# A gate product ahead of branch A's keys, and x's quarters issued between the first weight chunks

## The chip, the cores and the metric

The kernel runs on one Trainium2 chip, on all 8 of its cores (two dies, cores 0 to 3 and 4 to 7). The metric is the device time of the slowest core in microseconds (us). The median of three runs before the change is 658.16 us (657.3 to 660.46).

## What is computed

One layer of a decoder trunk with two parallel token mixers, for 256 tokens of width 2048, all in float32. The weights (about 220 MB) are read once by every core, so that no core talks to another.

```python
xn = rms_norm(x, norm_mix)
proj = xn @ w_in            # q,k,v,o,if of branch A; q,k,v of branch B; 2*D_MODEL gates
h_a = rms_norm(mlstm(qa, ka, va, if_pre)) * sigmoid(oa)
h_b = moba_attention(rms_norm(qb), rms_norm(kb), vb)
g = sigmoid(gates)
merged = g[..., :D] * (h_a @ w_branch_a) + g[..., D:] * (h_b @ w_branch_b)
x = x + merged @ w_out
x = x + square(relu(rms_norm(x) @ w_up)) @ w_down
```

## The kernel before, in words

**Who does what.** Four groups of 64 tokens times two halves of the output columns make the 8 cores. Each core projects its own 64 tokens, but the keys `kb` and `ka` of all 256 tokens, because its tokens attend to all of them.

**The weight stream.** All weights come from HBM through one ring of 14 slots in SBUF (`RING`), a slot holding a chunk of 1 MB. `SIZES` is the order of the stream and gives the number of chunks of each stage; `FIRST` and `END` are worked out from it, and `front_stream` packs the weights on the host in the same order. SyncE issues the transfers, singly for the first four chunks, then in units of two chunks (2 MB). Before each unit that would write over a slot it waits until TensorE has counted enough chunks as `used` (L318). So at most 14 chunks are landed or under way and not yet used. Ahead of the stream stand the four quarters of x (`x_rows`, 0.5 MB each) and the small tensor (L311, L313).

**TensorE.** Its order is written out by hand and consumes the stages as the stream brings them. `own_rows` (matmuls at L799) takes a chunk against the core's 64 tokens, about 2 us for a chunk. `all_rows` (L810, L813, L814) takes a key stage against 256 tokens in three float32r products of high and low parts; ScalarE (L416) makes the high part of each tile of weights and VectorE (L561) the low part, through four slots `w_parts`. It needs about 6.3 us for a chunk. `weighted_sums` (L967 to L969) takes no weights at all. The key stage `kb0` at the start is woven with `turn_x`, which transposes x quarter by quarter (L831) after `x_landed[q]`.

**The order around the change:** kb0, the input/forget gates (L879), qb, kb1, g0, qa, the transposes of kb1, **ka**, the scores of branch B (L934), g1, softmax transposes, oa, scores of branch A, `weighted_sums(0)`, vb0, transposes of branch A's weights, **g2**, `weighted_sums(1)`, vb1, g3, `weighted_sums(2)`, va, wb, wa, then `w_out`, `w_up`, `w_down` (the "back", from `w_back`).

**Gates.** The products g0, g2 and g1 all go to PSUM bank 0. ScalarE's `keep_gate(i, bank)` waits until TensorE has used the stage, then writes the sigmoid to `gates[:, i, :]` and counts `gate_kept`; TensorE waits for that count before it writes bank 0 again. `gates[:, 2, :]` holds `a_wide` until L918 has read it.

```python
def keep_gate(i, bank):
    act.wait_ge(used, END[f"g{i}"])
    act.activation(gates[:, i, :], ps[:, bank, :], ACT.Sigmoid, scale=rstd_own).then_inc(gate_kept, 1)
```

Of the kernel before, what the change touches and what calls it, by code (L numbers as in the profile page):

```python
# [27 lines left out]
M = S // P  # L28
# [4 lines left out]
N = 512  # L33
# [25 lines left out]
RING = 14  # L59
WARM = 4  # L60

SIZES = [("kb0", 4), ("qb", 8), ("kb1", 4), ("g0", 8), ("qa", 4), ("ka", 4), ("g1", 8), ("oa", 8), ("vb0", 4), ("g2", 8),
         ("vb1", 4), ("g3", 8), ("va", 8), ("wb", 8), ("wa", 8), ("out", 8 * NN), ("up", 8 * N_UP), ("down", UP_TILES // 2)]
FIRST, _at = {}, 0
for _name, _n in SIZES:
# [68 lines left out]
def build_program():  # L134
# [7 lines left out]
    with ExitStack() as ctx:  # L142
# [164 lines left out]

        @block.sync
        def _(sp):
            for i in range(4):  # L310
                sp.dma_start(x_rows[:, M * N * i:M * N * i + M * N], x_in[i]).then_inc(x_landed[i], 16)  # L311
                if i == 0:
                    sp.dma_start(small[:, :], small_in).then_inc(small_landed, 16)  # L313
            for c in range(N_CHUNKS):
                if c in UNIT_SIZE:
                    n = UNIT_SIZE[c]
                    if c + n > RING:
                        sp.wait_ge(used, c + n - RING)  # L318
                    w, at = (w_front, length_of(0, c)) if c < N_FRONT else (w_back, length_of(N_FRONT, c))
                    src = w[at:at + length_of(c, c + 1)].rearrange("(b a n) -> a b n", a=ROWS_A, b=ROWS_B)[:, :, 0:CHUNK * n]  # L320
                    if c < N_CHUNKS - 1:
                        sp.dma_start(ring[:, c % RING:c % RING + n, :].rearrange("p s n -> p (s n)"),  # L322
                                     src).then_inc(landed[c % RING], 16)
                if c == N_CHUNKS - 1:
                    for i in range(4):
                        a = LAST_PART * i
                        sp.dma_start(ring[:, c % RING, a:a + LAST_PART],
                                     src[:, :, a:a + LAST_PART]).then_inc(tail_landed[i], 16)
# [46 lines left out]
        def _(act):  # L375
# [3 lines that stand above are left out]
# [99 lines left out]
            act.wait_ge(used, END["qa"])  # L478
            act.activation(qa_rows, ps[:, 1, 0:JA * DK], ACT.Copy, scale=rstd_own).then_inc(qa_kept, 1)
            keep_kT(1, 6)  # L480
            split_weights("ka", 4, KT)
            act.wait_ge(split_used, SPLIT["ka"] + KT)
            for m in range(M):
# [30 lines left out]
                                      scale=rstd[:, m:m + 1])  # L514
            last.then_inc(w_hi_made, 1)

            keep_gate(2, 0)
            act.wait_ge(used, END["vb0"])
            keep_y(1)
            keep_gate(3, 1)  # L520
# [260 lines left out]
        def _(pe):  # L781
# [138 lines left out]
            last.then_inc(a_spread, 1)  # L920
            own_rows(FIRST["qa"], 4, 4, JA * DK, x_feat, half_of(1, 0, JA * DK))
            turn_k(1, 6)
            pe.wait_ge(q_kept, 1)
            pe.wait_ge(g_made, 1)
            all_rows("ka", 4)
# [8 lines left out]
                    last = pe.matmul(ps[T * h:T * h + T, 2 + j // 2, S * (j % 2):S * (j % 2) + S],  # L934
                                     qbT[:, j, T * h:T * h + T], kbT[:, JB * h + j, :], start=True, stop=True)
            last.then_inc(sc_made, 1)
            pe.wait_ge(gate_kept, 1)
            own_rows(FIRST["g1"], 8, 2, N, x_feat, half_of(0))
            pe.wait_ge(ka_kept, 1)
            for h in range(NA):  # L940
# [50 lines left out]
                for j in range(JA):  # L991
                    last = turn(5, JA * m + j, decay[:, j, P * m:P * m + P])
            last.then_inc(w_turned, 1)
            pe.wait_ge(gate_kept, 2)
            own_rows(FIRST["g2"], 8, 2, N, x_feat, half_of(0))
            weighted_sums(1, lambda m: pT_hi[:, m, 2:4, :], lambda m: pT_lo[:, m, 2:4, :])
            values_b(1)
            pe.wait_ge(oa_kept, 1)
# [114 lines left out]
def front_stream(w_in, w_a, w_b):  # L1113
# [10 lines left out]
    def values_b(j):  # L1124
        return packed(of_heads(VB, DH, j, JB), 8)

    parts = [packed(cols(KB, N), 4), packed(cols(QB, BLOCK), 2), packed(cols(KB + N, N), 4), gate(0), packed(cols(QA, N), 4),
             packed(cols(KA, N), 4), gate(1), packed(cols(OA, BLOCK), 2), values_b(0), values_b(1), gate(2), values_b(2),
             values_b(3), gate(3)]
    parts += [packed(of_heads(VA, DV, j, JA), 4) for j in range(JA)]  # L1130
    parts += [packed(w[:, BLOCK * n:BLOCK * n + BLOCK], 2) for w in (w_b, w_a) for n in range(NN)]
# [52 lines left out]
```

## Time and profile before

| | |
|---|---|
| median of 3 runs | 658.16 us (657.3, 658.16, 660.46) |
| profiled execution, its own time | 661.06 us |
| its span on the slowest core (core 6) | 659.5 us |
| spans of cores 0 to 3 | 656.0, 655.0, 656.6, 655.9 us |
| spans of cores 4 to 7 | 658.6, 658.8, 659.5, 658.2 us |
| moved by DMA on core 6 | 220.99 MB, mean 335 GB/s |
| busy: TensorE, VectorE, ScalarE, GpSimd | 84%, 14%, 14%, 1% |
| chain that ended last | TensorE 50%, DMA 47% |

The profile is that of the slowest core of one execution; the times on it start with the core's first instruction. A DMA share of 1.00 means that the 16 DMA engines of the core are busy all the time. The chain of waits follows the work that ended last back to the start, and the "DMA to landing" of a source line is the time from the issue of a transfer to its last byte.

### The profile page before, as it was taken

What the parts mean: (1) busy time and instruction counts of PE and PEld (TensorE: products, weight loads), DVE (VectorE), ACT (ScalarE), POOL (GpSimd) and SP (SyncE); (2) the same over time, 40 slices, a digit from 0 to 9 for tenths busy, and PEclk for the clock granted to TensorE, in tenths of its full rate; (3) what the DMA queues carried; (4) which work ended last, traced back from release to release, by engine and by line L of the source; (5) the groups of instructions that cost most, each with busy time, mean ns of one, the idle gap of its engine ahead of it and who ended that gap; (6) DMA issues with size and microseconds to landing.
All of it is one profiled execution on the core that took longest, in us unless ns stands there. A gap on an engine that the chain in (4) does not pass through costs nothing.

```text
span 659.5 us, 6781 instructions; the slowest of 8 cores (655.0 to 659.5 us)
## 1 busy us (share of the span) xinstructions
PE 552.9 (84%) x2714; PEld 276.6 (42%) x2714; DVE 95.3 (14%) x182; ACT 90.9 (14%) x194; POOL 8.9 (1%) x22
## 2 busy tenths in 40 slices
PE   3999999999999999999996876767776676777585
PEld 2783773783376584843332322222222222222122
DVE  1832421335020010101100000000000000000000
ACT  2452441524220110200000000000000000000000
POOL 0001010000000000000000000000000000000000
PEclk8888888888888898988889888898889989888899
DMA  8999999987999999999999999999999999999996
GB/s 249 342 339 335 347 342 340 338 306 275 326 348 345 343 348 342 347 335 350 347 337 351 341 345 344 345 348 344 348 345 342 346 343 341 345 347 345 338 345 221
DMA packets 17454, 220.99 MB, mean 335 GB/s; under 512 B 1936, under 2 KB 2320, under 8 KB 3344
## 3 DMA queue, kind: packets, MB, share of 16 engines
q1 hardware_dynamic: 17424, 220.57, 97.4%
q8 instruction: 22, 0.36, 0.2%
q14 instruction: 8, 0.07, 0.0%
HBM read 220.30 MB, written 0.26 MB: 334 GB/s over the span
## 4 chain that ended last, share of the span: by engine, by line
PE 50%; DMA 47%; SPq 2%; DVE 1%; issue 1%; ACT 0%; DVEq 0%; ACTq 0%
DMA ring<-w_back 45%; PE ps L799 30%; PE ps L810 4%; PE ps L813 4%; PE ps L814 4%; PE ps L967 2%; PE ps L968 2%; PE ps L969 2%; DMA ring<-w_front 2%; SPq L322 1%; PE ps L831 1%; PE ps L879 1%; PE ps L934 0%; SPq L311 0%; DVE w_parts L561 0%
## 5 line engine op out<-in xcount | busy, mean ns | idle before, releaser
L799 PE MATMUL ps<-ring,late 128*64 128x512 f32 x512 | 131.6, 659 | 56.8 <-DMA ring<-w_back 56.8
L799 PE MATMUL ps<-ring,y 128*64 128x128 f32 (+2 forms) x632 | 96.9, 464 | 26.4 <-DMA ring<-w_back 26.4
L799 PE MATMUL ps<-ring,xT_own 128*64 128x512 f32 (+1 forms) x448 | 107.3, 646 | 0.0
L799 PEld LDWEIGHTS ps<-ring,late 128*64 128x64 f32 x512 | 44.3, 150 | 138.0 <-issue 138.0
L799 PEld LDWEIGHTS ps<-ring,y 128*64 128x64 f32 x632 | 46.6, 149 | 75.4 <-issue 69.5
L799 PE MATMUL ps<-ring,x_rows 128*64 128x512 f32 x256 | 65.6, 671 | 8.2 <-DMA ring<-w_back 5.3
L799 PEld LDWEIGHTS ps<-ring,xT_own 128*64 128x64 f32 x448 | 35.5, 153 | 66.5 <-issue 63.2
L810 PE MATMUL ps<-w_parts,xh 128*128 128x512 f32 x96 | 42.6, 444 | 9.4 <-DVE w_parts L561 9.4
L799 PEld LDWEIGHTS ps<-ring,x_rows 128*64 128x64 f32 x256 | 22.5, 151 | 47.6 <-issue 47.4
L813 PE MATMUL ps<-w_parts,xh 128*128 128x512 f32 x96 | 41.9, 437 | 0.0
L814 PE MATMUL ps<-w_parts,xl 128*128 128x512 f32 x96 | 41.8, 435 | 0.0
L561 DVE TENSOR_TENSOR w_parts<-ring,w_parts 128x512 fp32r<-128x512 f32 x48 | 32.0, 688 | 37.6 <-ACT w_parts L416 37.5
L416 ACT ACTIVATE w_parts<-ring 128x512 fp32r<-128x512 f32 x48 | 28.8, 628 | 34.8 <-PE ps L814 23.8
L543 ACT ACTIVATE late<-ps,x_r 128x512 f32<-128x512 f32 x8 | 5.5, 687 | 187.1 <-PE ps L799 164.2
L810 PEld LDWEIGHTS ps<-w_parts,xh 128*128 128x128 f32 x96 | 21.1, 220 | 14.1 <-issue 10.0
L814 PEld LDWEIGHTS ps<-w_parts,xl 128*128 128x128 f32 x96 | 21.2, 220 | 4.4
L813 PEld LDWEIGHTS ps<-w_parts,xh 128*128 128x128 f32 x96 | 21.2, 220 | 4.1
L967 PE MATMUL ps<-pT_hi,xn_hi 128*128 128x256 f32 x64 | 18.7, 292 | 0.0
L968 PE MATMUL ps<-pT_lo,xn_hi 128*128 128x256 f32 x64 | 18.5, 288 | 0.0
L969 PE MATMUL ps<-pT_hi,xn_lo 128*128 128x256 f32 x64 | 18.4, 288 | 0.0
L771 DVE COPY y<-ps 128x512 f32<-128x512 f32 x8 | 5.5, 691 | 86.5 <-PE ps L831 86.5
L769 DVE TENSOR_TENSOR late<-late 128x512 f32<-128x512 f32 x8 | 5.5, 692 | 86.4 <-ACT late L543 86.4
(163 smaller groups left out, 287.2 us busy)
## 6 DMA issues: line engine op xcount, KB each, us to landing
ring<-w_back SPq DMA_DIRECT2D x51, 2048.0 KB, 38.3
ring<-w_front SPq DMA_DIRECT2D x46, 2048.0 KB, 18.4
ring<-w_back SPq DMA_DIRECT2D x9, 1024.0 KB, 37.6
ring<-w_front SPq DMA_DIRECT2D x4, 1024.0 KB, 15.7
x_rows<-x_rows_in SPq DMA_DIRECT2D x4, 512.0 KB, 7.2
ring<-w_back SPq DMA_DIRECT2D x4, 256.0 KB, 27.3
out_part<-early SPq DMA_DIRECT2D x2, 128.0 KB, 1.8
small<-small_in SPq DMA_DIRECT2D x1, 92.5 KB, 5.4
```

The costliest lines, as they stand in the source:

```text
L322: sp.dma_start(ring[:, c % RING:c % RING + n, :].rearrange("p s n -> p (s n)"), src).then_inc(landed[c % RING], 16)
L416: act.activation(w_parts[:, 0, n % SPLIT_SLOTS, :], ring[:, c % RING, a:a + N], ACT.Copy).then_inc(hi_made, 1)
L561: dve.tensor_tensor(w_parts[:, 1, n % SPLIT_SLOTS, :], ring[:, (FIRST[stage] + k // 4) % RING, a:a + N], w_parts[:, 0, n % SPLIT_SLOTS, :] ...
L799: done = pe.matmul(dst(h), feat(k, h), w[:, a:a + width], start=k == 0, stop=k == k_end - 1 and not more)
L810: done = pe.matmul(ps[:, bank + m, :], xh[:, k, tokens], w_hi, start=k == 0, stop=False)
L813: pe.matmul(ps[:, bank + m, :], xh[:, k, tokens], w_lo, start=False, stop=False)
L814: done = pe.matmul(ps[:, bank + m, :], xl[:, k, tokens], w_hi, start=False, stop=k == KT - 1)
L831: return pe.transpose(ps[:, bank, P * i:P * i + P], src, ident[:, :])
L879: last = pe.matmul(ps[IFW * q:IFW * q + IFW, 5, 0:S], w_if[:, k, :], x_part[:, k, :].bitcast(F32), start=r == 0 and x_part is xh, stop=r = ...
L967: pe.matmul(y_sum, xn_hi[:, a:a + P], weights_hi(m), start=m == 0, stop=False)
L968: pe.matmul(y_sum, xn_hi[:, a:a + P], weights_lo(m), start=False, stop=False)
L969: last = pe.matmul(y_sum, xn_lo[:, a:a + P], weights_hi(m), start=False, stop=m == M - 1)
```

## The change

It has two parts. SyncE issues x's quarter c just before weight chunk c for the first four chunks, so the order is x0, small, chunk 0, x1, chunk 1, x2, chunk 2, x3, chunk 3 and then the stream as it was. And the stage g2 moves in the stream, in TensorE's order and in ScalarE's order from behind vb0 to a place between qa and ka.

```diff
-SIZES = [("kb0", 4), ("qb", 8), ("kb1", 4), ("g0", 8), ("qa", 4), ("ka", 4), ("g1", 8), ("oa", 8), ("vb0", 4), ("g2", 8),
+SIZES = [("kb0", 4), ("qb", 8), ("kb1", 4), ("g0", 8), ("qa", 4), ("g2", 8), ("ka", 4), ("g1", 8), ("oa", 8), ("vb0", 4),
          ("vb1", 4), ("g3", 8), ...
@@ SyncE
-            for i in range(4):
-                sp.dma_start(x_rows[:, M * N * i:M * N * i + M * N], x_in[i]).then_inc(x_landed[i], 16)
-                if i == 0:
+            for c in range(N_CHUNKS):
+                if c < 4:
+                    sp.dma_start(x_rows[:, M * N * c:M * N * c + M * N], x_in[c]).then_inc(x_landed[c], 16)
+                if c == 0:
                     sp.dma_start(small[:, :], small_in).then_inc(small_landed, 16)
-            for c in range(N_CHUNKS):
@@ ScalarE
             keep_kT(1, 6)
+            keep_gate(2, 0)
             split_weights("ka", 4, KT)
...
-            keep_gate(2, 0)
             act.wait_ge(used, END["vb0"])
@@ TensorE
             turn_k(1, 6)
+            pe.wait_ge(gate_kept, 1)
+            own_rows(FIRST["g2"], 8, 2, N, x_feat, half_of(0))
             pe.wait_ge(q_kept, 1)
...
-            pe.wait_ge(gate_kept, 1)
+            pe.wait_ge(gate_kept, 2)
             own_rows(FIRST["g1"], 8, 2, N, x_feat, half_of(0))
...
-            pe.wait_ge(gate_kept, 2)
-            own_rows(FIRST["g2"], 8, 2, N, x_feat, half_of(0))
             weighted_sums(1, lambda m: pT_hi[:, m, 2:4, :], lambda m: pT_lo[:, m, 2:4, :])
```

The list `parts` of `front_stream` on the host changes in the same way. Line numbers of the changed kernel are higher by one from L318 on (L322 becomes L323, L799 becomes L800); between the place that g2 comes to and the place that it leaves they are higher by two on ScalarE and by three on TensorE (L934 becomes L937, L967 becomes L970).

The start of SyncE's queue, before the change (the names are the tensors moved, `ring` the weight ring):

```order
L311 DMA x_rows<-x_rows_in 128x1024
L313 DMA small<-small_in 128x185
L311 DMA x_rows<-x_rows_in 128x1024 x3
L322 DMA ring<-w_front 128x1x2048 x4
L322 DMA ring<-w_front 128x1x4096 x5
```

And with it:

```order
L313 DMA x_rows<-x_rows_in 128x1024
L315 DMA small<-small_in 128x185
L323 DMA ring<-w_front 128x1x2048
L313 DMA x_rows<-x_rows_in 128x1024
L323 DMA ring<-w_front 128x1x2048
L313 DMA x_rows<-x_rows_in 128x1024
L323 DMA ring<-w_front 128x1x2048
L313 DMA x_rows<-x_rows_in 128x1024
L323 DMA ring<-w_front 128x1x2048
L323 DMA ring<-w_front 128x1x4096 x5
```

Chunk 0 now stands behind one quarter of x in place of four; chunk 3 and all that follow stand behind the same bytes as before.

TensorE between the stages qa (256 wide) and ka (from `w_parts`), before:

```order
L799 MATMUL ps<-ring,xT_own 64x256 [waits landed12]
L799 MATMUL ps<-ring,xT_own 64x256 x7
L831 MATMUL ps<-ident,early 128x128 [waits k_scaled]
L831 MATMUL ps<-ident,early 128x128 x7
L810 MATMUL ps<-w_parts,xh 128x512 [waits q_kept,g_made,lo_made]
L813 MATMUL ps<-w_parts,xh 128x512
```

And with the change, from the same transposes of kb1 on:

```order
L832 MATMUL ps<-ident,early 128x128 [waits k_scaled]
L832 MATMUL ps<-ident,early 128x128 x7
L800 MATMUL ps<-ring,xT_own 64x512 [waits gate_kept,landed0]
L800 MATMUL ps<-ring,xT_own 64x512 x3
L800 MATMUL ps<-ring,xT_own 64x512 [waits landed0]
L800 MATMUL ps<-ring,xT_own 64x512 x3
L800 MATMUL ps<-ring,xT_own 64x512 [waits landed2]
```

The 64 matmuls of g2 now stand between those transposes and ka, behind a wait for the first gate.

ScalarE at the same place, before (`early` are the kept rows of qa and kept keys of branch B, `w_parts` the high parts of ka's tiles from the fifth on):

```order
L479 ACTIVATE early<-ps,rstd 128x256 [waits used]
L392 ACTIVATE early<-ps,small 128x512 [waits k_turned]
L392 ACTIVATE early<-ps,small 128x512
L416 ACTIVATE w_parts<-ring 128x512 [waits landed0,split_used]
L416 ACTIVATE w_parts<-ring 128x512 [waits split_used] x3
```

And with the change:

```order
L480 ACTIVATE early<-ps,rstd 128x256 [waits used]
L393 ACTIVATE early<-ps,small 128x512 [waits k_turned]
L393 ACTIVATE early<-ps,small 128x512
L379 ACTIVATE gates<-ps,rstd 128x512 [waits used]
L417 ACTIVATE w_parts<-ring 128x512 [waits landed8,split_used]
L417 ACTIVATE w_parts<-ring 128x512 [waits split_used] x3
```

The sigmoid of g2, with its wait for the end of g2 on TensorE, now stands ahead of the fifth tile of ka.

## Rows read from the trace of the kernel before

**Rows 1.** Spans and granted clocks: span us, mean clock of TensorE.

```profile
...
core 2: 656.6 us, clock 0.926
...
core 6: 659.5 us, clock 0.881
...
die 0 (median of its cores): 656.0 us, clock 0.928
die 1 (median of its cores): 658.7 us, clock 0.888
```

**Rows 2.** Page, DMA queues: packets, MB, share of 16 engines' span.

```profile
q1 hardware_dynamic: 17424, 220.57, 97.4%
```

**Rows 3.** Windows of core 6: stretch, busy by engine, PEclk, DMA share, GB/s.

```profile
4.00:16.00 12.00, 2.81 (x16) 1.93 (x14) 1.57 (x6) 2.21 (x6) 0.00 (x0) 0.81 0.99 294
...
100.00:140.00 40.00, 40.00 (x194) 25.20 (x191) 11.10 (x20) 14.39 (x23) 0.00 (x0) 0.82 0.99 338
140.00:162.00 22.00, 22.00 (x94) 11.77 (x94) 9.93 (x13) 8.48 (x15) 0.00 (x0) 0.81 0.75 271
...
148.00:150.00 2.00, 2.00 (x15) 1.19 (x15) 0.00 (x0) 1.54 (x3) 0.00 (x0) 0.81 0.05 16
...
156.00:158.00 2.00, 2.00 (x12) 0.56 (x9) 1.40 (x2) 2.00 (x3) 0.00 (x0) 0.81 0.03 8
...
400.00:600.00 200.00, 141.07 (x560) 49.20 (x556) 10.38 (x15) 4.81 (x7) 0.00 (x0) 0.91 1.00 345
```

**Rows 4.** The same windows on core 0, of die 0.

```profile
100.00:140.00 40.00, 40.00 (x230) 27.93 (x228) 15.65 (x27) 17.20 (x28) 0.00 (x0) 1.00 0.99 340
140.00:162.00 22.00, 22.00 (x98) 8.19 (x96) 7.31 (x6) 9.77 (x16) 0.00 (x0) 0.87 1.00 338
```

**Rows 5.** Windows of the stalled stretch, core 6 and then core 7.

```profile
144.00:160.00 16.00, 16.00 (x71) 7.78 (x71) 6.23 (x9) 7.22 (x13) 0.00 (x0) 0.81 0.65 233
...
144.00:160.00 16.00, 16.00 (x72) 7.24 (x73) 7.35 (x10) 7.22 (x13) 0.00 (x0) 0.81 0.81 302
```

**Rows 6.** Chain of core 6: start us, us, what.

```profile
3.46 11.81 DMA ring<-w_front
...
17.69 0.43 PE ps L813
...
37.09 0.26 PE ps L813
...
148.51 2.26 PE ps L934 x16
...
167.57 2.25 PE ps L831 x16
...
207.22 16.96 PE ps L799 x64
...
320.34 30.28 DMA ring<-w_back
```

**Rows 7.** Source L322 on core 6: the unit issued at 155.1 us.

```profile
DMA to landing us min/median/max: 9.7/9.7/9.7
```

**Rows 8.** Source L322 on core 6: the unit issued at 173.6 us.

```profile
DMA to landing us min/median/max: 17.4/17.4/17.4
```

**Rows 9.** Source L322 on core 6: the unit issued at 239.9 us.

```profile
DMA to landing us min/median/max: 11.6/11.6/11.6
```

**Rows 10.** Source L322 on core 0, all units issued from 140 to 320 us.

```profile
DMA to landing us min/median/max: 22.3/34.5/39.7
```

**Rows 11.** Instructions of core 6 in time: start us, us, what, [idle before].

```profile
113.37 0.69 ACT L378 ACTIVATE gates<-ps,rstd 128x512 f32<-128x512 f32 x1
...
156.70 1.23 DVE L683 TENSOR_TENSOR early<-early,p_inv 128x1024 f32<-128x1024 f32 x1
...
167.66 1.28 ACT L378 ACT_TABLE_LOAD   x1 [7.74 <-PE ps L799]
168.96 0.69 ACT L378 ACTIVATE gates<-ps,rstd 128x512 f32<-128x512 f32 x1
```

More of the change, by code:

```diff
@@ L1125, in values_b @@
         return packed(of_heads(VB, DH, j, JB), 8)
-    parts = [packed(cols(KB, N), 4), packed(cols(QB, BLOCK), 2), packed(cols(KB + N, N), 4), gate(0), packed(cols(QA, N), 4),
-             packed(cols(KA, N), 4), gate(1), packed(cols(OA, BLOCK), 2), values_b(0), values_b(1), gate(2), values_b(2),
+    parts = [packed(cols(KB, N), 4), packed(cols(QB, BLOCK), 2), packed(cols(KB + N, N), 4), gate(0), packed(cols(QA, N), 4), gate(2),
+             packed(cols(KA, N), 4), gate(1), packed(cols(OA, BLOCK), 2), values_b(0), values_b(1), values_b(2),
              values_b(3), gate(3)]
```

## The prediction

> **What bounds the kernel now.** I read the spans and clocks of all cores first, then the DMA queue, then the windows of two cores, then the chain, and last the time from issue to landing of single units of the weight stream.
>
> The spans show two different dies in one execution: die 0 ends at 656.0 us with a mean clock of 0.928, die 1 at 658.7 us with 0.888, and core 6 is last with 659.5 us [rows 1]. The stream's queue keeps the 16 DMA engines busy for 97.4% of the span [rows 2], and from 400 to 600 us their share is 1.00 at 345 GB/s [rows 3]. So the kernel is bound by its transfers; what can be won is the time in which they stand still or run slowly. On core 6 there is one such place: from 140 to 162 us the share is 0.75, with 0.05 and 0.03 in its two worst stretches of 2 us [rows 3]. Core 0 has 1.00 over the same 22 us [rows 4]. The cause is TensorE. From 100 to 140 us it was granted 0.82 on core 6 [rows 3] and 1.00 on core 0 [rows 4]; it is busy without a break on both. On core 6 ka, 96 matmuls of 0.26 us, ends only at 148.51 us [rows 6]; that is 25 us for 4 chunks while the stream could bring 8, and the ring of 14 is full. The landings say how near that is: the unit issued at 155.1 us landed 9.7 us later [rows 7], and that was too late to keep the engines busy, while the unit issued at 239.9 us, 11.6 us ahead of its landing [rows 9], stands in a stretch with full share. I take 11.6 us as the lead that costs nothing. On core 0 the shortest lead from 140 to 320 us is 22.3 us [rows 10].
>
> The chain of core 6 is one DMA to 15.3 us [rows 6], then TensorE nearly all the way, and the DMA again from 320.34 us [rows 6]. TensorE's front therefore sets no end by itself. It only matters through the slots that it frees.
>
> **The change, part by part.**
>
> *x between the chunks.* No byte is added. Chunk 0 lands at 3.46 + 11.81 = 15.27 us [rows 6], behind four quarters of x (2.10 MB), the small tensor (0.09 MB) and itself (1.05 MB). Now three quarters, 1.57 MB, stand behind it. At the 294 GB/s of 4 to 16 us [rows 3] that is 5.3 us sooner; at 345 GB/s [rows 3] 4.6 us. I take 5.3, since the row is that of this very stretch. Chunk 0 then lands at about 9.9 us, x1 at 11.7, chunk 1 at 15, x2 at 16.7, chunk 2 at 20, x3 at 21.6 and chunk 3 at 25, each before its use in the woven key stage moved forward by 5.3 us. So the whole front of TensorE moves forward by 5.3 us on every core. By itself this shortens nothing, as the stream is the bound, but every slot comes free 5.3 us sooner.
>
> *g2 ahead of ka.* The 64 matmuls cost the same 16.96 us [rows 6] in the new place. They use 8 chunks in the time in which the stream brings 5.6, so ka begins with the ring emptier by about 2.4 chunks. All slots waited for during ka and after it are now those of chunks 8 places later in the stream. The tightest unit was the one issued at 155.1 us. Its successor, four units later, was issued at 173.6 us and landed 17.4 us after it, at 191.0 [rows 8]. It will be issued at 155.1 + 17.0 - 5.3 = 166.8 us and is due at 191.0 less what the stream gains, so its lead is about 20 us. The stall of 140 to 162 us goes. Without the head start it would still be 15 us, so either part alone seems enough at this place.
>
> *Where g2 left.* `weighted_sums(0)`, vb0 and `weighted_sums(1)` now follow one another, 32 us with only 4 chunks used. At the end of that row as many chunks have been used, at the same time, as before. So the next tight unit is the one of 239.9 us: its lead becomes 11.6 + 5.3 minus the stream's gain. With a gain of 3.5 us it is 13.4 us, and above 11.6. This is where the head start is needed.
>
> *ScalarE.* `keep_gate` of g2 needs a table load of 1.28 us and 0.69 us [rows 11] ahead of the fifth tile of ka. TensorE has four tiles ready, 24 matmuls of 0.26 us [rows 6] or 6.3 us. That hides the 2.0 us; without cover they would cost 2.0. The exponentials of the softmax then need a table of their own again, another 1.28 us. Their result stood ready at 156.70 + 1.23 = 157.9 us [rows 11] and is wanted at 167.57 us [rows 6], 9.6 us later. I put both at nothing. The added wait of TensorE for the first gate meets a sigmoid that ends at 114.06 us [rows 11], while g2 cannot start before 148.51 - 25.3 = 123.2 (both less the 5.3).
>
> *What the stall is worth.* From above: (1 - 0.75) x 22 = 5.5 us on core 6 [rows 3]. From below: the dies differ by 2.7 us [rows 1]. Against the median of die 0, the twin without a stall, core 6 lost 659.5 - 656.0 = 3.5 us [rows 1], and I take that, because a stalled core lends its share to its neighbour: from 144 to 160 us cores 6 and 7 together moved 233 + 302 = 535 GB/s [rows 5] in place of 2 x 345, so each lost (690 - 535) / 690 x 16 = 3.6 us, though core 6 stood still for longer.
>
> The Trainium skill (HBM Reference, Specifications) says that two cores share a domain of about 716 GB/s, some 358 GB/s each, while one alone reaches more. By that rule the joint 3.6 us is the right price; by core 6's own idle share it would be 5.5 us and the sum lower by 2.0 us on that core.
>
> *The sum.* Core 6 comes to 659.5 - 3.5 = 656.0 us; its bounds are 654.0 and 656.8. But cores of die 0 lose nothing now and gain nothing, and the slowest of them has 656.6 us [rows 1]. The span goes from 659.5 to 656.6 us, and the profiled execution from 661.06 to 658.2 us. The median of the runs, 658.16, already stands there: most of them seem to have little of the stall, and the lowest is 657.3. The change takes away the upper end of their spread more than it moves the middle. I forecast **657.7 us** for the median, midway between 657.3 and 658.2, a gain of 0.1%. A measurement of this kernel can tell about 0.5% (3.3 us) from no change.
>
> **The rivals.**
>
> *The stall comes back at the next tight place.* If TensorE does not start earlier, because the first product waits for something else than chunk 0, the unit of 239.9 us has a lead of 11.6 - 3.5 = 8.1 us and the stream loses there what it won at 148 us. For it: that lead is short on core 6 [rows 9]. Against it: the chain goes straight from the DMA of chunk 0 to the first product [rows 6]. This is also the case in which interleaving does nothing. The profiled time would stay at 661.1 us and the median between 658.2 and 660.5.
>
> *The front becomes later: slower.* The first matmuls of kb0 took 0.43 us, the pace of the lower level, 1.2 GHz, after TensorE had stood waiting for chunk 0, and later ones 0.26 [rows 6]. If the clock stayed at that level through kb0, some 84 more of its 96 matmuls would cost 0.17 us each, 14.3 us against a head start of 5.3, and TensorE would be 9.0 us later than before. With a lead of 11.6 us needed at 239.9, the stream would be as much later: 661.06 + 9.0 = 670 us. It counts as slower from 661.5 us, from a front that is 0.4 us later than before. Against it: TensorE will now wait for a shorter time before kb0, and is busy after it as before.
>
> *The start itself gets faster.* From 4 to 16 us the engines moved 294 GB/s at a share of 0.99 [rows 3]. If larger packets between those of x lifted this to 345, 12 x (1 - 294/345) = 1.8 us would go from every core: 657.7 - 1.8 = 655.9 us. Against it: the share says that the engines were busy with the same packets that they will have. A gain above 0.5% would need 654.9 us, so this and the lowest bound of the stall together.
>
> **How the numbers follow.** The forecast has 0.75: the two leads are worked out and die 0 shows the kernel without a stall. The stall's return has 0.13, the later front 0.05, the faster start 0.07. The range must hold 8 in 10. Below it goes to the fastest run less the faster start, 657.3 - 1.8 = 655.5; above to 660.3, nearly the slowest run before, which takes in the stall's return. Faster than 654.9 has 0.04, half of the faster start; slower than 661.5 has 0.05, the later front; the rest, 0.91, is within 0.5%.
>
> **What would show it.** In the profile of the changed kernel the second matmul of kb0 should start at about 12.4 us in place of 17.69 [rows 6], the DMA share should be near 1.00 from 140 to 162 us on all cores, and ka should end at about 160 us on a core with clock 0.81. No unit from 140 to 320 us should have a lead under 11.6 us, and both dies should end near 656 us. The forecast is wrong if the share falls below 0.9 in some window near 160 or 240 us, if TensorE waits for a gate or for `w_parts` inside ka, or if die 1 still ends 2 us behind die 0.

## The result, and the profile after

The changed kernel takes 660.43 us (median of 21 runs, 657.97 to 666.41), the kernel before 657.74 us beside it. The ratio is 1.0040 with a 95% interval of 1.0023 to 1.0056: slower by 0.4%, where 657.7 us was forecast, a gain of 0.1% that would count as no difference. The profiled run took 661.05 us. The ratios here and the pairs counted in the last table leave out the few executions in which one die was over 1% longer at a lower clock, or the time over 1.5% above the fastest.

Spans and clocks of all cores of the changed kernel:

```profile
...
core 2: 656.2 us, clock 0.910
core 3: 659.5 us, clock 0.908
...
die 0 (median of its cores): 656.0 us, clock 0.913
die 1 (median of its cores): 654.3 us, clock 0.944
```

Now die 0 has the last core, number 3, and the two cores 2 and 3 share the lowest clock of the chip. The stream's queue still has the share of [rows 2], 97.4%.

Core 3 stands where core 6 stood before. Its windows (us, busy time of PE, PEld, DVE, ACT and POOL, then granted clock, DMA share and GB/s), and then those of core 0, a core that has 0.81 only from 231 us:

```profile
104.00:132.00 28.00, 21.00 (x98) 7.82 (x94) 0.00 (x0) 0.86 (x4) 0.00 (x0) 0.88 1.00 346
144.00:236.00 92.00, 92.00 (x599) 63.78 (x599) 23.66 (x35) 24.64 (x45) 0.00 (x0) 0.81 0.99 342
236.00:240.00 4.00, 4.00 (x66) 4.00 (x62) 0.00 (x0) 0.00 (x0) 0.00 (x0) 0.81 0.42 156
276.00:280.00 4.00, 4.00 (x34) 2.45 (x30) 0.00 (x0) 0.00 (x0) 0.00 (x0) 0.81 0.66 242
140.00:162.00 22.00, 22.00 (x96) 16.86 (x96) 7.52 (x13) 7.23 (x12) 0.00 (x0) 0.85 1.00 348
```

```profile
104.00:132.00 28.00, 18.94 (x87) 7.14 (x84) 1.02 (x2) 1.75 (x4) 0.00 (x0) 0.94 0.99 345
236.00:240.00 4.00, 4.00 (x18) 1.33 (x16) 0.00 (x0) 0.00 (x0) 0.00 (x0) 0.81 0.99 348
140.00:162.00 22.00, 22.00 (x110) 14.79 (x110) 8.46 (x14) 8.37 (x16) 0.00 (x0) 1.00 1.00 344
```

Two things are to be seen. The stall of [rows 3] is gone: from 140 to 162 us the share is 1.00. (No core of this execution had 0.81 before 144 us, so it tests that place less hard than the one before; a harder test comes with the experiments.) And the transfers of core 3 now have gaps at two later places, in idle time (1 - 0.42) x 4 = 2.3 us at 236 us and (1 - 0.66) x 4 = 1.4 us at 276 us. In the 28 us from 104 to 132 TensorE was busy for 21.00 us on core 3 and for 18.94 us on core 0. Before, it was busy in every microsecond of such a stretch [rows 3, 4].

The instructions of TensorE in time on core 3 (start us, us, what, [idle before it and what ended it]), at the start, and then in g2 and at the head of ka:

```profile
12.69 0.76 PE L811 MATMUL ps<-w_parts,xh 128*128 128x512 f32 x1 [5.60 <-DVE w_parts L562]
13.25 0.63 PE L814 MATMUL ps<-w_parts,xh 128*128 128x512 f32 x1
```

```profile
107.64 3.65 PE L800 MATMUL ps<-ring,xT_own 128*64 128x512 f32 x16
112.19 3.65 PE L800 MATMUL ps<-ring,xT_own 128*64 128x512 f32 x16 [0.90 <-DMA ring<-w_front]
119.52 10.05 PE L800 MATMUL ps<-ring,xT_own 128*64 128x512 f32 x32 [3.67 <-DMA ring<-w_front]
132.92 0.76 PE L811 MATMUL ps<-w_parts,xh 128*128 128x512 f32 x1 [3.36 <-DVE w_parts L562]
```

And g2 on core 0, at the full clock:

```profile
106.45 3.65 PE L800 MATMUL ps<-ring,xT_own 128*64 128x512 f32 x16
112.49 3.65 PE L800 MATMUL ps<-ring,xT_own 128*64 128x512 f32 x16 [2.39 <-DMA ring<-w_front]
118.17 3.65 PE L800 MATMUL ps<-ring,xT_own 128*64 128x512 f32 x16 [2.03 <-DMA ring<-w_front]
124.33 5.35 PE L800 MATMUL ps<-ring,xT_own 128*64 128x512 f32 x16 [2.51 <-DMA ring<-w_front]
131.82 0.47 PE L811 MATMUL ps<-w_parts,xh 128*128 128x512 f32 x1 [2.14 <-DVE w_parts L562]
```

The head start is there at the beginning: the second product of kb0 starts at 13.25 us against 17.69 [rows 6], and on each core the first one comes 4.3 to 5.7 us sooner than on the same core before. Core 3 gives back 1.6 us of it in two waits in kb1, at 59 and 65 us. In g2 the rest is lost. Core 0 waits four times, 2.39, 2.03, 2.51 and 2.14 us, three of them for chunks of g2 and the last for the first tile of ka. At the full clock g2 eats two chunks in 3.65 us, and the stream needs 2 x 1.05 MB at 345 GB/s = 6.1 us for them.

ScalarE on core 3, after the first gate:

```profile
135.08 1.28 ACT L379 ACT_TABLE_LOAD   x1
136.37 0.69 ACT L379 ACTIVATE gates<-ps,rstd 128x512 f32<-128x512 f32 x1
136.96 1.14 ACT L417 ACTIVATE w_parts<-ring 128x512 fp32r<-128x512 f32 x2
138.70 0.63 ACT L417 ACTIVATE w_parts<-ring 128x512 fp32r<-128x512 f32 x1 [0.60 <-PE ps L815]
```

The table load of 1.28 us and the sigmoid stand in front of the fifth tile. It starts at 136.96 us and those after it wait for TensorE, so TensorE never waited for them.

What this does to the ring shows at the end of `weighted_sums(1)`, where as many chunks have been used as before. On core 0, the first products behind it, of the kernel before and then of the changed one:

```profile
214.65 1.53 PE L799 MATMUL ps<-ring,y 128*64 128x128 f32 x24
```

```profile
223.32 2.95 PE L800 MATMUL ps<-ring,y 128*64 128x128 f32 x50
```

TensorE is there 8.7 us **later** than before, not 5.3 earlier. The unit of the stream issued at that moment had this time from issue to landing, before (issued at 218.5 us) and with the change (227.1 us):

```profile
DMA to landing us min/median/max: 30.4/30.4/30.4
```

```profile
DMA to landing us min/median/max: 20.6/20.6/20.6
```

On core 3, for the same unit (issued at 237.3 us) and for the one at 276.4 us:

```profile
DMA to landing us min/median/max: 10.6/10.6/10.6
```

```profile
DMA to landing us min/median/max: 10.8/10.8/10.8
```

So the lead fell from 30.4 to 20.6 us on a core with the full clock, which costs nothing, and is 10.6 on core 3, where the engines are idle for the 2.3 us above. Core 3 lost the other 10 us behind g2. In the windows above it has 0.81 from 144 to 236 us, and the records of the clock say 0.81 from 144 to 303 us on cores 2 and 3, from 231 us on cores 0 and 1, and never on cores 4 to 7. The chain of core 3 (start us, us, what) gives the stages:

```profile
10.39 47.03 DMA ring<-w_front
...
98.63 32.59 DMA ring<-w_front
...
132.92 0.76 PE ps L811
158.44 2.26 PE ps L937 x16
...
232.83 25.37 PE ps L800 x192
```

The 96 products of ka take from 132.9 to 158.4 us, and the row after them is left at 232.8 us, 9.4 us behind core 0. The DMA is now in the chain up to 131 us twice, for 47.03 and 32.59 us, where [rows 6] had TensorE from 17.69 to 320.34 us.

### The profile page after: what moved, and what is told of

It reads as the page before. It is cut to its first block, busy times and chain, and to the rows that moved or that the text cites. A ratio compares the mean times of both kernels' runs of the same rounds, so it can differ in the third digit from the quotient of the medians.

```text
span 659.5 us, 6783 instructions; the slowest of 8 cores (652.7 to 659.5 us)
## 1 busy us (share of the span) xinstructions
PE 539.5 (82%) x2714; PEld 271.6 (41%) x2714; DVE 94.7 (14%) x182; ACT 92.9 (14%) x196; POOL 8.9 (1%) x22
## 3 DMA queue, kind: packets, MB, share of 16 engines
q1 hardware_dynamic: 17424, 220.57, 97.4%
## 4 chain that ended last, share of the span: by engine, by line
DMA 57%; PE 39%; SPq 3%; DVE 1%; issue 1%; ACT 0%; DVEq 0%; ACTq 0%
DMA ring<-w_back 45%; PE ps L800 24%; DMA ring<-w_front 12%; PE ps L811 2%; PE ps L815 2%; PE ps L814 2%; SPq L323 2%; PE ps L970 2%; PE ps L972 2%; PE ps L971 2%; PE ps L832 1%; SPq L313 0%; PE ps L937 0%; DVE w_parts L562 0%; PE ps L1092 0%
## 5 line engine op out<-in xcount | busy, mean ns | idle before, releaser
L800 PE MATMUL ps<-ring,late 128*64 128x512 f32 x512 | 131.8, 660 | 59.8 <-DMA ring<-w_back 58.6
L800 PE MATMUL ps<-ring,y 128*64 128x128 f32 (+2 forms) x632 | 94.8, 458 | 30.3 <-DMA ring<-w_back 30.3
L800 PE MATMUL ps<-ring,xT_own 128*64 128x512 f32 (+1 forms) x448 | 103.4, 623 | 4.6 <-DMA ring<-w_front 4.6
L800 PEld LDWEIGHTS ps<-ring,late 128*64 128x64 f32 x512 | 44.1, 150 | 141.6 <-issue 141.6
L800 PEld LDWEIGHTS ps<-ring,y 128*64 128x64 f32 x632 | 47.1, 151 | 76.7 <-issue 70.3
L800 PE MATMUL ps<-ring,x_rows 128*64 128x512 f32 x256 | 62.8, 645 | 10.0 <-DMA ring<-w_back 7.9
L800 PEld LDWEIGHTS ps<-ring,xT_own 128*64 128x64 f32 x448 | 34.6, 149 | 68.6 <-issue 66.1
L811 PE MATMUL ps<-w_parts,xh 128*128 128x512 f32 x96 | 40.2, 418 | 11.0 <-DVE w_parts L562 11.0
L800 PEld LDWEIGHTS ps<-ring,x_rows 128*64 128x64 f32 x256 | 21.7, 147 | 47.6 <-issue 47.4
L814 PE MATMUL ps<-w_parts,xh 128*128 128x512 f32 x96 | 39.3, 410 | 0.0
L815 PE MATMUL ps<-w_parts,xl 128*128 128x512 f32 x96 | 39.2, 408 | 0.0
L811 PEld LDWEIGHTS ps<-w_parts,xh 128*128 128x128 f32 x96 | 19.3, 201 | 16.9 <-issue 13.1
L815 PEld LDWEIGHTS ps<-w_parts,xl 128*128 128x128 f32 x96 | 19.3, 201 | 4.2
L814 PEld LDWEIGHTS ps<-w_parts,xh 128*128 128x128 f32 x96 | 19.4, 202 | 3.8
L970 PE MATMUL ps<-pT_hi,xn_hi 128*128 128x256 f32 x64 | 19.7, 307 | 0.0
```

What stands on the lines that cost most here:

```text
L800: done = pe.matmul(dst(h), feat(k, h), w[:, a:a + width], start=k == 0, stop=k == k_end - 1 and not more)
L811: done = pe.matmul(ps[:, bank + m, :], xh[:, k, tokens], w_hi, start=k == 0, stop=False)
L814: pe.matmul(ps[:, bank + m, :], xh[:, k, tokens], w_lo, start=False, stop=False)
L815: done = pe.matmul(ps[:, bank + m, :], xl[:, k, tokens], w_hi, start=False, stop=k == KT - 1)
L970: pe.matmul(y_sum, xn_hi[:, a:a + P], weights_hi(m), start=m == 0, stop=False)
```

## The experiments

Two theories were formed from these traces. **Theory A, the ring**: g2 overtakes the stream ahead of ka, the head start is lost in waiting, and in the stretch from `weighted_sums(0)` to `weighted_sums(1)`, which now uses 4 chunks in some 32 us, the stream comes to a stop because the ring is full. It costs time only on a core that has lost 10 us more by its clock. **Theory B, the clock**: the waiting of TensorE in g2 makes the stretches at 0.81 behind it more frequent. The rivals are that x between the chunks is the cause (theory C), that the change of order costs by itself, and that the clock has nothing to do with what TensorE did.

The experiments used three chips. Beside each ratio the table at the end of this section counts pairs of cores (0 and 1, 2 and 3, and so on), as the two cores of a pair always share their stretches at 0.81.

**The change again, and its two parts.** Apart from the first, these kernels undo one half: g2 alone,

```diff
-            for c in range(N_CHUNKS):
-                if c < 4:
-
-                    sp.dma_start(x_rows[:, M * N * c:M * N * c + M * N], x_in[c]).then_inc(x_landed[c], 16)
-                if c == 0:
+            for i in range(4):
+                sp.dma_start(x_rows[:, M * N * i:M * N * i + M * N], x_in[i]).then_inc(x_landed[i], 16)
+                if i == 0:
                     sp.dma_start(small[:, :], small_in).then_inc(small_landed, 16)
+            for c in range(N_CHUNKS):
```

and x alone, with g2, its gate, its wait and its chunks back behind vb0:

```diff
-SIZES = [... ("qa", 4), ("g2", 8), ("ka", 4), ("g1", 8), ("oa", 8), ("vb0", 4),
+SIZES = [... ("qa", 4), ("ka", 4), ("g1", 8), ("oa", 8), ("vb0", 4), ("g2", 8),
```

> The changed kernel again, beside the parts. The 21 runs shown gave a ratio of 1.004 (1.0023 to 1.0056). Theory A (starved, then late): with g2 ahead of ka, TensorE at full clock overtakes the stream inside g2 and stands waiting for chunks for some 8 us (104 to 132 us); from ka on its time hangs on the stream, and the row of vb0 between two sums, with 4 chunks used, comes too late for the ring on a core whose clock falls to 0.81: idle engines near 237 and 277 us. Expected 1.003 to 1.005. Theory B (clock): the waiting lets the clock fall, and the long 0.81 from 144 us on is its result. Same time expected, 1.003 to 1.005.

> Only g2 moves; x's quarters all stand ahead of chunk 0 as before. Theory A: the head start is lost in the wait inside g2 anyway, so ka starts at the same 132 us as with both parts, with about 5 us less waiting before it, and the ratio is again 1.003 to 1.005. Theory C (x's order does the harm): ratio 1.000, within 0.1%. Theory B: less waiting, so less of it, about 1.002.

> Only x's quarters are interleaved; g2 stays behind vb0. Theory A: TensorE starts 4 to 5 us sooner, is not starved before ka, the stall at 146 to 158 us is gone and the one at 237 us does not come; ratio 0.996 to 1.000. Theory C: 1.003 to 1.005. Should it be below 1, it beats both kernels.

On one chip, with the kernel before at 658.22 us: the change 660.26 us, ratio 1.0031 (1.0000 to 1.0061); g2 alone 659.56 us, 1.0001 (0.9978 to 1.0024); x alone 658.25 us, 0.9983 (0.9961 to 1.0004). Theory A had 1.003 to 1.005 for g2 alone and missed it; 1.0001 is the figure of theory C, but theory C also had 1.003 to 1.005 for x alone, and that missed by more. The medians stand in the order of theory A, and the three intervals overlap. The profiles say more. With x alone no core had a lead under 24.5 us from 140 to 345 us, not even cores 0 and 1, which were at 0.81 from 187 us on. With g2 alone, cores 2 and 3 (0.81 from 60 to 220 us) had leads down to 9.0 us and ended at 660.0 and 658.2 us. They are what the prediction reckoned with, cores at 0.81 through all of g2. Core 2 in g2 and in two windows:

```profile
120.50 17.03 PE L799 MATMUL ps<-ring,xT_own 128*64 128x512 f32 x64
```

```profile
140.00:162.00 22.00, 22.00 (x86) 18.31 (x84) 8.31 (x12) 7.08 (x12) 0.00 (x0) 0.81 1.00 347
236.00:240.00 4.00, 4.00 (x78) 4.00 (x74) 0.34 (x1) 0.00 (x0) 0.00 (x0) 1.00 0.65 238
```

There g2 takes 17.03 us and waits for nothing, the stall of 140 to 162 us is gone, and the gap near 237 us is there, although TensorE had not waited there: the lost slack of that place and a low clock ahead of it are enough. The other six cores of g2 alone waited 4.7 to 7.6 us from 104 to 134 us, where the eight of the change had waited 7.9 to 10.9 us; cores 6 and 7 of them had 0.81 from 142 to 303 us and leads down to 8.7 and 10.5 us, and yet ended at 655.3 and 656.9 us, so a short lead does not cost every core the same.

In the change again it was cores 6 and 7 that had 0.81 from 144 us. Their windows from 238 to 240 us, core 6 and then core 7, and the shortest, median and longest lead of core 6 from 140 to 320 us:

```profile
238.00:240.00 2.00, 2.00 (x16) 0.92 (x14) 0.00 (x0) 0.00 (x0) 0.00 (x0) 0.81 0.96 401
```

```profile
238.00:240.00 2.00, 2.00 (x34) 2.00 (x32) 0.00 (x0) 0.00 (x0) 0.00 (x0) 0.81 0.50 131
```

```profile
DMA to landing us min/median/max: 9.1/22.2/33.1
```

The short lead goes with g2 ahead of ka, and needs x's order neither to come nor to go. What x's order adds is waiting in g2, and in the table below more pairs at a low clock: 32 of 48 in the change, 19 of 48 with g2 alone.

**The full ring.** The products with the low parts of the weights are left out of `weighted_sums(0)` and `(1)`, so the outputs lack that correction; TensorE passes the stretch with few chunks some 8 us sooner, and all else stays.

```diff
                             pe.matmul(y_sum, xn_hi[:, a:a + P], weights_hi(m), start=m == 0, stop=False)
-                            pe.matmul(y_sum, xn_hi[:, a:a + P], weights_lo(m), start=False, stop=False)
+                            if i == 2:
+                                pe.matmul(y_sum, xn_hi[:, a:a + P], weights_lo(m), start=False, stop=False)
```

> The changed kernel without the product of the low parts of the weights in the first two weighted sums (32 of 96 matmuls in each, some 4 us each); its output is the less exact for it. Everything up to the scores of branch A is as in the changed kernel, the wait inside g2 and the clock's falls with it. Theory A (starved, then late): the row of vb0 between two sums gets 8 us shorter, the unit that was issued 9 to 10 us ahead of its landing on cores at 0.81 gets a lead of about 17, no engine is idle near 237 and 277 us, and the ratio is 0.997 to 1.000, though as many cores as before have a mean clock near 0.91. If the slow clock did harm in another way than through the ring, 1.002 to 1.004.

657.83 us, ratio 0.9998 (0.9972 to 1.0025), with the kernel before at 658.77 us. Cores 6 and 7 had the same stretch at 0.81, from 144 to 303 us, as in the repeat of the change, and the waits in g2 stayed. But the leads and the windows of core 6 read:

```profile
DMA to landing us min/median/max: 16.9/26.3/39.3
```

```profile
144.00:236.00 92.00, 92.00 (x626) 61.08 (x627) 23.21 (x34) 23.99 (x44) 0.00 (x0) 0.81 1.00 345
236.00:240.00 4.00, 4.00 (x18) 1.18 (x16) 0.00 (x0) 0.00 (x0) 0.00 (x0) 0.81 0.93 324
276.00:280.00 4.00, 4.00 (x30) 2.18 (x28) 0.00 (x0) 0.66 (x4) 0.00 (x0) 0.81 0.98 340
```

A lead of 16.9 us in place of 9.1, and hardly a gap, in spite of 0.81. Cores 6 and 7 ended at 653.9 and 653.5 us. That is theory A's half: the loss needs the ring to be full for as long as it is in this row. The ratio's interval still overlaps that of the change; what the two kernels differ in clearly is the span of pairs at a low clock, 655.2 against 657.3 us in the table below.

**g2 without waiting.** Useless products, 128x512 against the identity, keep TensorE busy ahead of g2 while the stream fills the ring.

```diff
             pe.wait_ge(gate_kept, 1)
+            for _ in range(18):
+                pe.matmul(ps[:, 0, :], ident[:, :], x_rows[:, 0:N], start=True, stop=True)
             own_rows(FIRST["g2"], 8, 2, N, x_feat, half_of(0))
```

> The changed kernel with 18 more float32 matmuls of 128x512 (about 8 us at full clock) on TensorE between the transposes of kb1 and g2; nothing reads their sums. They fill the wait for chunks. Theory A: on cores at full clock they cost nothing, ka starts at the same 132 to 134 us, and the time is that of e0 within 0.1 to 0.2%. Theory B: the clock does not fall to its lower level at 119 to 137 us, the long 0.81 stretch does not follow, and the ratio goes back to 1.000. If TensorE's front set the end, 8 us or 1.2% more.

They took 15.6 us, 0.87 us each, and not the 8 expected. In spite of that the median was 657.86 us, ratio 1.0004 (0.9975 to 1.0033), with the kernel before at 658.22, and 2.4 us under the change on the same chip. g2 then ran its 64 products in 13.96 us without a wait, and on six cores the clock did not fall between 18 and 278 us; cores 0 and 1 had 0.81 from 208 us. The lead at the unit of 226 us was 22.3 us on core 6, hardly longer than with the change. So the ring had hardly more room; what differed was the clock. The intervals of the two ratios still overlap, but the counts of pairs at a low clock lie well apart, 18 of 48 against 32 of 48.

**Waiting against working, without g2.** In the order of x alone, TensorE either waits ahead of ka for the first chunk of g1, or works for the same time.

```diff
             pe.wait_ge(g_made, 1)
+            pe.wait_ge(landed[UNIT_OF[32] % RING], 16 * landings(32))
             all_rows("ka", 4)
```

```diff
             turn_k(1, 6)
+            pe.wait_ge(gate_kept, 1)
+            for _ in range(13):
+                pe.matmul(ps[:, 0, :], ident[:, :], x_rows[:, 0:N], start=True, stop=True)
             pe.wait_ge(q_kept, 1)
```

> x's quarters interleaved, g2 at its old place, and TensorE waits ahead of ka until the unit of chunks 32 and 33 has landed (about 118 us): some 11 us idle. Theory B (a wait ahead of dense key matmuls brings the long 0.81 soon after it): more cores near a mean clock of 0.91 than with the busy twin and than the 2.7 of 8 of the kernel without a wait, and a spell that starts 10 to 15 us behind ka's start. Theory A alone: as many as without it; the shortest lead on cores at full clock falls from 25 to about 14 us, on cores in a spell under 10, which costs 1 to 4 us in such runs.

> The same as the kernel with the wait, with 13 float32 matmuls of 128 x 512 (about 11 us at full clock) in place of the wait, whose sums nobody reads. TensorE is as late at ka but was never idle. Theory B: fewer cores near a mean clock of 0.91 than with the wait and a lower median, by 1 to 2 us. Theory A alone: both kernels alike.

With the kernel before at 658.77 us again, waiting: 664.71 us, ratio 1.0094 (1.0061 to 1.0126). Working: 659.92 us, 1.0019 (0.9987 to 1.0052). The wait on core 6 was one of 9.7 us, the work 11.3 us. Windows of core 5 with the wait, and then with the work:

```profile
108.00:122.00 14.00, 4.29 (x10) 3.48 (x11) 1.08 (x2) 1.63 (x3) 0.00 (x0) 0.56 0.99 346
140.00:150.00 10.00, 10.00 (x48) 6.02 (x48) 2.71 (x5) 1.54 (x3) 0.00 (x0) 0.81 0.96 326
152.00:154.00 2.00, 2.00 (x10) 0.65 (x8) 1.18 (x2) 2.00 (x5) 0.00 (x0) 0.81 0.02 8
242.00:244.00 2.00, 2.00 (x36) 2.00 (x34) 0.00 (x0) 0.00 (x0) 0.00 (x0) 0.81 0.36 131
```

```profile
108.00:122.00 14.00, 14.00 (x42) 7.74 (x41) 1.61 (x3) 2.34 (x4) 0.00 (x0) 1.00 0.99 346
140.00:150.00 10.00, 10.00 (x58) 3.95 (x58) 5.00 (x9) 6.06 (x13) 0.00 (x0) 1.00 0.99 334
152.00:154.00 2.00, 2.00 (x12) 0.72 (x10) 1.95 (x1) 0.00 (x0) 0.00 (x0) 1.00 1.03 352
```

After the wait, six of the eight cores had 0.81 from between 123 and 129 us until 288 us (cores 6 and 7 also from 93 to 113 us, ahead of it). After the work, no core had it before 191 us. On the cores at 0.81 the transfers then had gaps near 152, 202, 242 and 280 us, and their spans were 659.0 to 665.4 us, while cores 2 and 3 of the same execution waited like them, had the full clock back from 124 us and ended at 656.4 and 654.6 us. That is theory B's half, and the clearest pair of all, as its two intervals do not meet: the same delay costs 0.9% if it is waited and, if it is worked, 0.2% with an interval that takes in no cost at all.

**On other chips.**

> x's quarters interleaved alone, once more, beside the changed kernel on one chip. The first time gave 0.9983 (0.9961 to 1.0004). Both theories: no wait ahead of ka, a shortest lead of about 25 us at full clock, ratio 0.996 to 1.000.

> The changed kernel with 9 filling matmuls ahead of g2. In the first filled kernel 18 of them took 15.6 us, twice what I had reckoned; 9 take 7.8 us, the length of the wait itself. Theory A with B (the wait costs reserve and brings the spell of 0.81 at 144 us): the wait inside g2 is nearly gone, ka starts at the same 132 us, fewer cores show a mean clock near 0.91 than in the changed kernel beside it, and the median is 1.5 to 2.5 us lower than its median. Theory A alone: the same as the changed kernel.

> The changed kernel as the twin of the two others of this call: ratio 1.003 to 1.005, about 5 of 8 cores near a mean clock of 0.91.

> The change a third time, beside e12. Both theories: more cores with a long stretch at 0.81 than in e12 if starving in g2 brings those stretches about; their transfers stand still near 237 and 277 us, leads there 9 to 11 us. Median 1 to 3 us above that of the kernel before on the same chip.

> The change with 18 products of the transpose identity and x_rows (15.6 us at full clock, results unused) ahead of g2, as e4_filled. If the waiting of TensorE ahead of ka brings the stretches at 0.81 on: median at that of the kernel before within 1 us, and 1 to 2 us under e11, though 15.6 us of useless work are added. If the stretches come from anything else (the load that follows, the chip alone): as many cores with them as in e11, and a median equal to e11 or above it.

On the second chip (before: 656.28 us) x alone took 656.87 us, 1.0013 (0.9994 to 1.0031), the change with 9 of the products (7.9 us) 658.51 us, 1.0031 (1.0015 to 1.0048), and the change itself 657.32 us, 1.0018 (1.0006 to 1.0031). The expectations missed at four points. The gain hoped for from x alone isn't there; the half dose was not better than none; the change stayed under the 1.003 to 1.005 expected of it; and only 2 of its 44 pairs were low, not half. The half dose had left a wait: the cores still stood 2.6 to 3.8 us ahead of ka, and between 130 and 137 us the clock fell to its lower level on six of the eight. In the change's profile on this chip theory A's half comes again: cores 4 and 5 had 0.81 from 141 to 304 us, leads down to 8.9 and 9.9 us, and shares of 0.71 and 0.33 from 236 to 240 us.

On the third chip (before: 656.48 us) the change took 658.62 us, 1.0019 (1.0004 to 1.0035), and with all 18 products 656.97 us, 1.0012 (1.0001 to 1.0023). The medians are 1.6 us apart, as expected, but the ratios' intervals overlap again. The gaps and short leads expected in the change's own profile were not there: all its eight cores had waited 7.1 to 10.9 us in g2 and ahead of ka, and none was granted 0.81. So the wait makes the long stretch likelier and does not bring it each time. In the 18 products and g2 on core 6 of that last kernel, and in two windows of its core 3, no wait and no fall of the clock is left:

```profile
106.14 15.62 PE L926 MATMUL ps<-x_rows,ident 128*128 128x512 f32 x36
121.69 13.95 PE L800 MATMUL ps<-ring,xT_own 128*64 128x512 f32 x64
```

```profile
104.00:132.00 28.00, 28.00 (x110) 11.93 (x108) 1.30 (x3) 2.03 (x4) 0.00 (x0) 1.00 1.00 346
144.00:236.00 92.00, 92.00 (x720) 64.28 (x720) 24.83 (x36) 25.44 (x47) 0.00 (x0) 1.00 1.00 343
```

**All runs together.** A pair counts as low if the mean clock of its two cores is under 0.93 (the pairs fall into two groups, mostly at 0.90 to 0.92 and 0.94 to 0.96). The span is that of the later core of the pair; its median over the pairs is given.

| kernel | pairs low | span, low pairs | span, other pairs |
|---|---|---|---|
| before, first chip | 45 of 132 | 656.0 | 654.9 |
| before, first chip, beside the short sums and the last pair | 27 of 84 | 655.4 | 654.7 |
| the change, runs of the result | 49 of 84 | 657.5 | 655.0 |
| the change, first chip | 32 of 48 | 657.3 | 655.4 |
| g2 alone | 19 of 48 | 657.2 | 655.0 |
| x alone | 16 of 48 | 655.3 | 655.2 |
| change with short sums | 24 of 48 | 655.2 | 655.4 |
| change, filled with 18 | 18 of 48 | 655.7 | 655.2 |
| x alone, waiting | 23 of 28 | 662.1 | 655.3 |
| x alone, working | 19 of 48 | 655.6 | 655.2 |
| before, second and third chip | 1 of 188 | 652.8 | 653.6 and 653.8 |
| x alone, second chip | 0 of 44 | | 654.0 |
| filled with 9, second chip | 6 of 32 | 657.4 | 654.0 |
| the change, second chip | 2 of 44 | 658.0 | 654.6 |
| the change, third chip | 3 of 44 | 657.7 | 654.0 |
| filled with 18, third chip | 0 of 48 | | 654.6 |

Read down the third column first. A low pair costs 1.9 to 3.7 us with g2 ahead of ka, 0.7 to 1.1 us in the kernel before, and at most 0.5 us where the ring has more room (x alone, short sums) or the low clock comes late (filled with 18; in its profile from 208 us). Read the second column for the clock: the change has more low pairs than the kernel before on every chip (on the second and third too few to weigh), waiting has the most, and the filled kernels with no wait left have as few as the kernel before. The kernel ends with its slowest core, so one low pair among four is enough: in the change's repeat on the first chip the last core was in a low pair in all 12 runs. On the second chip the nine runs of the change without a low pair had a median of 657.0 us, the two others 659.5; the kernel before had 656.3 without one. On the third the change's eight without one had 657.5 us, the kernel before 656.5.

## Why the prediction was wrong, point by point

**The start** was nearly right. On core 3 chunk 0 was issued at 2.0 us and landed 9.1 us later, at 11.1 against 9.9 forecast, and the second product of kb0 started at 13.25 against 12.4. "Each before its use" held but for 0.17 and 0.23 us in kb0. On core 3 the first products of kb0, nine of 96, ran at a pace of 0.43 us and the later ones at 0.23, so the rival of a later front is out; and from 4 to 16 us the cores moved 270 to 313 GB/s, not 345, so the one of a faster start is out too.

**The stall at 148 us** was placed rightly: the share from 140 to 162 us is 0.99 or 1.00 on all eight cores, and it is 1.00 on core 2 of g2 alone, which had 0.81 all that time. "Either part alone seems enough at this place" came true too, for g2. The price of 3.5 us can't be read from these runs. That ka of core 3 ended at 158.44 us, near the 160 forecast, is luck: only the waits ahead of it made it begin as late as 132.9 us, and its 25.5 us passed at three different clocks.

**ScalarE's table loads** cost nothing, as forecast; TensorE waited for no gate.

**That g2's 64 products "cost the same 16.96 us" in the new place, behind a front 5.3 us ahead "on every core", is the step that failed.** It put the wait for chunks inside g2 at nothing. The working followed core 6, the core at 0.81, through the whole change. There g2 takes 17 us, as on core 2 of g2 alone. At the full clock it takes 14 us, and what stands ahead of it has run 10 us faster too, so TensorE arrives at g2 with 2 of its 8 chunks landed: core 0 waits after every second chunk. The prediction says that "ka begins with the ring emptier by about 2.4 chunks"; on a core with the full clock the ring had no such 2.4 chunks to give. Core 0 waited 9.1 us there and ahead of ka, and 3.9 us more in oa, and its head start of 5.3 us became a delay of 8.7 us at the end of `weighted_sums(1)`.

**"Its lead becomes 11.6 + 5.3 minus the stream's gain", 13.4 us**, was therefore too high. Core 3 issued that unit at 237.3 us, 2.6 us sooner than core 6 did [rows 9], not 5.3; the unit landed 3.6 us sooner, so 11.6 + 2.6 - 3.6 = 10.6 us, the measured one. The bound itself was good: 11.6 us cost nothing, and at 10.6 the engines were idle for 2.3 us.

**The rival of the stall's return is what happened**, at the place it named, with 0.13 given to it. Its cause was given wrongly: TensorE did start earlier, and lost it again in g2. Its time, a median between 658.2 and 660.5 us, holds the measured 660.43, which lies just above the range of 655.5 to 660.3 given for the whole. The rest of its reasoning, an exchange of one stall for another on the core at 0.81, does not hold: most runs before had no stall to give in exchange. So the hit in the time is in part luck.

**The clock was taken as given.** The sum carried die 0 and die 1 of the one profile over to the changed kernel. Before, in that profile, die 1 had 0.81 from 30 to 190 us with short breaks and in several stretches after it, and in many other runs it is other cores. With the change it struck more of them: on the first chip 32 pairs of 48 were low, beside 45 of 132 of the kernel before. That most runs before "seem to have little of the stall" was right, and was the warning: the gain at 148 us was open to few runs, the loss at 237 us to most. The Trainium skill (TensorE: Matmul & The Clock Gate, Part 1) says that a peak-current limiter takes a whole die to 13/16 of the clock once three of its cores run dense matmuls, and holds it while the load lasts. This case agrees with the level (0.81) and not with the extent: with the change cores 2 and 3 had it from 144 us and cores 0 and 1 of the same die from 231 us, and cores 4 to 7 never had it under the same load. In the profile before the change it is nearer to the page: the four cores of die 0 had four stretches of 15 us together to within 2 us, from 60, 145, 225 and 263 us.

What stays open: why the wait makes a long stretch at 0.81 likelier, and which pairs it strikes; whether the half dose of filling was worse than the change or only unlucky (6 low pairs of 32 against 2 of 44); and the 0.1 to 0.15% that the change still costs with no low pair, 657.0 against 656.3 us on the second chip and 657.5 against 656.5 on the third. On these two chips that is a good part of the whole loss, and neither theory explains it. x alone has 656.7 us on the second, so over half of it comes there with x's order or with nothing at all, as the interval for x alone takes in 1; the kernel filled with 18 products has 657.0 us on the third, with no low pair and no wait, and an interval of 1.0001 to 1.0023. The theories A and B together account for 3.7 us of gaps on core 3 of the 5.2 us between its span and the median of die 1.

## What to carry to other kernels

When work is moved ahead in a kernel bound by its transfers, walk through the schedule once with TensorE at its full clock and once at 0.81: the fast one shows where it overtakes the stream, the slow one where the ring runs full. Stages that use many bytes in little time belong between those that use few; g2 stood well between vb0 and `weighted_sums(1)`, and took that place's slack away when it left. And a wait of TensorE need not be free time, even where it sets no end: here 10 to 12 us of waiting cost more than 11 us of useless products.

## What the runs showed of the hardware that was not expected

The two cores of a pair shared their long stretches at 0.81 to within about 1 us in every profile. All the long ones of the experiments and of the change, counted over the short falls to the lower level inside them, lasted 159 to 165 us: those behind a wait (144 to 303, 141 to 304, 128 to 288 us) and those without one (60 to 220 us with g2 alone, 191 to 351 us in x alone, working). So what differed between the kernels is how often and when such a stretch began, and not how long it was. Before those behind a wait TensorE had stood waiting and gone on at the lower level of 1.2 GHz, and then at 1.00 for 5 to 10 us; only on cores 6 and 7 of x alone, waiting, did 0.81 follow the lower level at once. Chips differ: the kernel before had 45 low pairs of 132 on the first and one of 188 on the two others, whose medians were 1.9 and 1.7 us lower.

While one core of a pair moves less the other goes faster. In the windows of 238 to 240 us of the change's repeat, above, core 7 moved 131 GB/s and core 6 401, against 345 GB/s in the long run [rows 3]. That speaks for the joint price that the prediction took for a stall (by it cores 2 and 3 of the change, with 254 and 156 GB/s from 236 to 240 us, lost 1.6 us each there and not the 2.3 us that core 3 was idle), and agrees with the Trainium skill (HBM Reference, Specifications), by which a core reaches more than its 358 GB/s when its neighbour is idle.

A product of the identity with 512 columns of x took 0.87 us, as two records of 0.43 us each, nearly four times the 0.23 us from one product of ka to the next at the same full clock, though both have 512 columns.
